# A hybrid encoder layer on eight cores: roots and convolutions of the recurrence reordered, and the output copy, the normalisation and the last scaling

## The chip, the cores and the metric

One Trainium2 chip, 8 cores, each of which runs the same program on its own data; cores 0 to 3 are one die, 4 to 7 the other. There is no communication between them. The metric is the device time of the slowest core in microseconds. A core has five engines with a queue each: PE (matrix), DVE (vector), ACT (scalar functions), POOL (general), SP (issues transfers). They meet only in semaphores.

## The reference

```
hn = rms_norm(x, mix_norm);  q, k, v, xr, xg = split(hn @ w_in)
q, k = rope(rms_norm(q)), rope(rms_norm(k))            # 8 query heads, 2 key heads, width 64
y_attn = softmax(q k^T / 8) v                          # bidirectional, 4096 tokens
xc = conv4(xr) + conv_b                                # depthwise
a = exp(8 * sigmoid(xc wa + ba) * log_sigmoid(lam));  u = sqrt(1 - a*a) * sigmoid(xc wx + bx) * xc
hr = scan_forward(a[0], u[0]) + scan_backward(a[1], u[1]);  y_lru = hr * gelu(xg)
h = x + concat(rms_norm(y_attn), rms_norm(y_lru)) @ w_out
h = h + square(relu(rms_norm(h) @ w_up)) @ w_down
h = h + sigmoid(rms_norm(h) @ w_ple_gate) * (p @ w_ple_proj)
out = rms_norm(h)
```

Batch 4, 4096 tokens, width 1024, one layer. A core takes half of a sequence (2048 own tokens) as queries and for the MLP, and computes keys, values and the recurrent branch's input for all 4096.

## The kernel before

All activations lie with channels on the 128 partitions and tokens along the free axis. The kernel has four stages. **Input:** the combined projection, in blocks of 512 tokens. **Recurrence:** convolutions, gates, roots and scans. **Attention with work beside it:** 512 steps of exponentials in 256 pairs, and from pair 20 on the units of the output projection and the MLP put into slots, one list per pair. **LAST:** the units that are left once attention is over.

**Recurrence.** There are 4 groups of 128 channels (cc) and 24 gates (GATES), six per cc: the backward direction over four pieces of 1024 tokens, then the forward one over the two own pieces. Gate g uses the convolution CONV_OF[g]: in each cc pieces 0, 1, 2, 3, 3, 2. A convolution (conv on PE, two halves of 10 matmuls with diagonal weights in dg) is summed with its bias by DVE (xc) and cast to bf16 by POOL (xcb); xc and xcb have four buffers each. A gate is 2 + 2 matmuls of 512 columns on PE (gate), two tanh on ACT into la and li (gate), an exponential of la (decay), and DVE's product of li and xc (gmul). ROOTS = 4 gates make a batch: ACT loads the square-root table, and for each gate squares la into one of three lr buffers (square, which waits for the product of three gates before) and takes the root (root_of). DVE multiplies (mul), scans (scan, tensor_tensor_scan of 1024) and, for forward pieces, adds both directions into YLF. la and li have N_SET = 6 sets; gate g waits for scan g - 6.

The order on PE is the list STEPS. PSUM is used as four pairs of banks in turn: each gate half (g, ty) and each convolution takes the next pair (HOLDERS, pair_of) and waits until the one four places before has been emptied, by ACT for a gate, by DVE for a convolution. The order on ACT is gate(g), for g a multiple of 4 the roots of the batch before, then decay(g). The order on DVE is gmul(g), the convolutions of CONVS_AFTER[g], and of_batch, which spreads the products and scans of the batch before over the next four g.

**Attention.** Step n has two score matmuls of 512 columns for two heads (qk), one exponential of 1024 columns on ACT into PT[n % 4] (exp), and value and denominator matmuls for a pair of steps (pv): 8 value matmuls with 32 columns of V each into bank 4, 4 with ones into bank 5. After 16 pairs the sums of four heads' 512 queries are complete: ACT copies bank 4 out (sums_out), DVE transposes bank 5 in 32 x 32 blocks, adds the two halves (four additions of 16 columns on 32 partitions), takes reciprocals, transposes back and multiplies (normalise), POOL squares (y_sq). Four such units make one block tb of 512 tokens; assq(tb) sums the squares on PE, ACT makes the root, DVE scales (yan). The block ends are at pairs 64, 128, 192, 256.

On PE at a pair that is a multiple of 16 the slot's units come ahead of pv. The units are out, up, down (4 parts each), pgate and proj for d = 0 to 7, hssq (sum of squares and root) and fin (final scaling). A unit leaves its sum in bank 6 or 7 in turn and waits until ACT or DVE has emptied it. At pair 128 the slot has pgate 4 and proj 3 of block 0, at 129 pgate 5 and proj 4, at 130 assq 1 and pgate 6; pairs 192 to 194 have the same of block 1. pgate is multiplied by the root on DVE (gz), goes through tanh on ACT, and is combined with proj and added to H on DVE; POOL squares H for the next norm.

**Tail.** For block 3, ACT writes each H slice times the final gain to fgh as it comes, POOL squares it, PE sums the squares, ACT loads the logarithm table and makes the root, and DVE and POOL multiply four slices each, which SP stores by turns.

## Time and profile before

| | us |
|---|---|
| median of 3 runs | 1427.59 |
| fastest run | 1427.20 |
| profiled execution | 1426.44 |
| its span on the slowest core (4) | 1424.9 |
| spans of the other cores | 1418.9 to 1423.1 |
| PE busy | 1228.1 |
| ACT busy | 908.9 |
| DVE busy | 613.5 |
| POOL busy | 464.0 |

The time of a run is that of its slowest core with what lies around the span, here 1.5 us. Busy times overlap, and each is a sum over stages with different limits. In the stretches below all times are microseconds from the start of the span on core 4.

### The profile page before, as it was taken

What the parts mean: (1) busy time and instruction counts of PE and PEld (TensorE: products, weight loads), DVE (VectorE), ACT (ScalarE), POOL (GpSimd) and SP (SyncE); (2) the same over time, 40 slices, a digit from 0 to 9 for tenths busy, and PEclk for the clock granted to TensorE, in tenths of its full rate; (3) what the DMA queues carried; (4) which work ended last, traced back from release to release, by engine and by line L of the source; (5) the groups of instructions that cost most, each with busy time, mean ns of one, the idle gap of its engine ahead of it and who ended that gap; (6) DMA issues with size and microseconds to landing.
All of it is one profiled execution on the core that took longest, in us unless ns stands there. A gap on an engine that the chain in (4) does not pass through costs nothing.

```text
span 1424.9 us, 35742 instructions; the slowest of 8 cores (1418.9 to 1424.9 us)
## 1 busy us (share of the span) xinstructions
PE 1228.1 (86%) x13643; PEld 520.5 (37%) x13688; DVE 613.5 (43%) x898; ACT 908.9 (64%) x1122; POOL 464.0 (33%) x461
## 2 busy tenths in 40 slices
PE   3799998657277768999998999999889999999995
PEld 1355553212022223344433344443334443444442
DVE  1578774888851212322215342221624321364216
ACT  4444567988999998656667766667677677230014
POOL 1445541111002203432213743221464321236314
PEclk9899999977589999999999999999999999999998
DMA  8722559999910060332221342522124242354431
GB/s 187 143 38 38 79 70 118 104 113 109 113 21 1 1 207 32 98 112 99 90 100 52 98 149 91 179 91 91 60 68 150 91 149 91 119 161 175 152 141 60
DMA packets 45235, 144.03 MB, mean 101 GB/s; under 512 B 13456, under 2 KB 22800, under 8 KB 34192
## 3 DMA queue, kind: packets, MB, share of 16 engines
q1 hardware_dynamic: 32480, 110.29, 22.8%
q0 software_dynamic: 12592, 31.46, 18.4%
q8 instruction: 115, 1.88, 0.5%
q14 instruction: 48, 0.39, 0.1%
HBM read 164.81 MB, written 29.36 MB: 136 GB/s over the span
## 4 chain that ended last, share of the span: by engine, by line
PE 69%; ACT 13%; issue 7%; DVE 7%; DMA 2%; POOL 1%; DVEq 0%; ACTq 0%; SPq 0%; POOLq 0%
PE ps L676 69%; ACT PT L999 7%; ACT lr L999 2%; ACT L1006 1%; ACT la L999 1%; DMA xT<-xT 1%; DMA tabS<-ropeS 1%; DVE HF L1477 1%; DVE gz L1298 1%; DVE xc L1295 0%; DVE gz L1292 0%; DVE li L1298 0%; DVE H L1298 0%; ACT li L999 0%; DVE fgh L1292 0%
## 5 line engine op out<-in xcount | busy, mean ns | idle before, releaser
L999 ACT ACTIVATE PT<-ps,misc 128x1024 bf16<-128x1024 f32 x512 | 537.2, 1121 | 190.7 <-PE ps L676 190.6
L676 PE MATMUL ps<-hb,ring 128*32 128x512 bf16 (+1 forms) x3646 | 230.0, 384 | 10.2 <-DVE gz L1292 9.5
L676 PE MATMUL ps<-AT,ring 128*32 128x512 bf16 (+1 forms) x3033 | 232.8, 379 | 0.5 <-issue 0.2
L676 PE MATMUL ps<-QT,KT 64*128 64x512 bf16 x1024 | 171.7, 390 | 68.7 <-ACT PT L999 63.2
L676 PE MATMUL ps<-PT,VX 128*32 128x512 bf16 x3072 | 217.7, 389 | 0.1
L483 POOL TENSOR_TENSOR AT<-rl 128x512 bf16<-128x512 f32 x128 | 137.8, 1078 | 182.3 <-DVE rl L1295 181.8
L1295 DVE TENSOR_SCALAR rl<-ps 128x512 f32<-128x512 f32 x128 | 88.1, 690 | 205.4 <-PE ps L676 202.1
L1292 DVE TENSOR_TENSOR gz<-ps,rr 128x512 f32<-128x512 f32 x64 | 44.2, 691 | 276.7 <-PE ps L676 274.6
L676 PEld LDWEIGHTS ps<-AT,ring 128*32 128x32 bf16 (+1 forms) x3040 | 106.3, 97 | 115.0 <-issue 1.5
L676 PEld LDWEIGHTS ps<-hb,ring 128*32 128x32 bf16 (+1 forms) x3648 | 103.6, 98 | 118.8 <-issue 20.8
L676 PEld LDWEIGHTS ps<-QT,KT 64*128 64x128 bf16 x1024 | 38.8, 94 | 201.0 <-issue 200.5
L676 PEld LDWEIGHTS ps<-PT,VX 128*32 128x32 bf16 x3072 | 60.9, 96 | 123.8 <-issue 95.2
L676 PE MATMUL ps<-xT,winf 128*128 128x512 bf16 x371 | 93.2, 394 | 11.7 <-DVE winf L1295 6.0
L483 POOL TENSOR_TENSOR sqn<-H 128x512 f32<-128x512 f32 x49 | 51.0, 1041 | 158.0 <-DVE H L1292 125.8
L676 PE MATMUL ps<-XR,dg 128*128 128x512 bf16 x316 | 80.9, 408 | 10.2 <-ACT la L999 9.7
L999 ACT ACTIVATE hbl<-H,prm 128x512 bf16<-128x512 f32 x16 | 11.3, 720 | 105.9 <-DVE H L1292 105.9
L483 POOL TENSOR_TENSOR ysq<-y 128x512 bf16<-128x512 f32 x16 | 17.5, 1096 | 173.0 <-DVE y L1292 173.0
L676 PE MATMUL ps<-hbl,ring 128*128 128x512 bf16 x313 | 70.0, 379 | 0.5
L676 PE MATMUL ps<-xcb,wbd 128*128 128x512 bf16 x92 | 30.7, 434 | 43.9 <-ACT la L999 23.5
L578 POOL CAST xcb<-xc 128x1024 bf16<-128x1024 f32 x16 | 25.4, 1586 | 120.4 <-DVE xc L1295 120.4
L676 PE MATMUL ps<-winq,xT 128*128 128x256 bf16 (+1 forms) x380 | 62.5, 314 | 0.3
L676 PEld LDWEIGHTS ps<-xT,winf 128*128 128x128 bf16 x384 | 37.5, 101 | 51.7 <-issue 17.5
(136 smaller groups left out, 1447.4 us busy)
## 6 DMA issues: line engine op xcount, KB each, us to landing
ring<-wbf SPq DMA_DIRECT2D x80, 1024.0 KB, 4.8
wbf<-wst POOLq DMA_DIRECT2D x20, 1024.0 KB, 103.3
H<-xT SPq DMA_DIRECT2D x4, 2048.0 KB, 13.3
xT<-xT POOLq DMA_DIRECT2D x7, 1024.0 KB, 10.6
out<-H SPq DMA_DIRECT2D x24, 256.0 KB, 7.0
wsq<-w_in SPq DMA_DIRECT2D x8, 384.0 KB, 8.5
wsf<-w_in SPq DMA_DIRECT2D x8, 256.0 KB, 8.9
wsg<-w_in SPq DMA_DIRECT2D x8, 256.0 KB, 9.2
```

The costliest lines, as they stand in the source:

```text
L483: return e.tensor_tensor(out=out, in0=in_, in1=in_, op=ALU.mult)
L578: e.tensor_copy(out=xcb[n % 4].full(), in_=xc[n % 4].full()).then_inc(s_xcb, 1)
L676: return e.matmul(out, lhsT=lhsT, rhs=rhs, start=start, stop=stop)
L999: return e.activation(out=out, in_=in_, func=func, **kw)
L1006: e.preload_act_table_set(TABLES[names[0]])
L1292: return e.tensor_tensor(out=out, in0=in0, in1=in1, op=op)
L1295: return e.tensor_scalar(out=out, in0=in0, scalar1=s1, scalar2=None, op0=op0)
L1298: return e.scalar_tensor_tensor(out=out, in0=in0, scalar=scalar, in1=in1, op0=op0, op1=op1)
L1477: e.tensor_tensor_scan(out=o_, data0=a_, data1=u_, initial=init, op0=ALU.mult, op1=ALU.add).then_inc(s_scan, 1)
```

## The change

On ACT, roots(b - 1) stand ahead of gate 4b instead of behind it. The convolutions get a new order: two of them (CONVS_BESIDE_ROOTS) go into DVE's first part of a batch, between its products and scans, and on PE ahead of the gate of the next batch that FIRST_GATES names; 0, 1, 2, 3, 8 and 9 stand alone. In PE's list a conv's two halves now stand together. In attention, the value matmuls of the four 32-partition groups alternate between the halves of PT, with the rows of w_out and of the gain ag put to match on the host. sums_out moves behind the pair's second exponential. The transpose of the denominators (denominators) is split off normalise, and the slot's first unit stands between the two; the additions are two, on 64 partitions each. POOL's y_sq moves a slot later, but at block ends a slot earlier. In the tail, ACT takes the last square and has its table loaded behind the last tanh, and DVE does all eight products.

```diff
--- before.py
+++ after.py
@@ -80,17 +80,17 @@
 N_SET = 6
 ROOTS = 4
 
-CONV_WITH = {g_: {2: 4 * (g_ // 6) + 4, 3: 4 * (g_ // 6) + 5, 5: 4 * (g_ // 6) + 6, 0: 4 * (g_ // 6) + 3}[g_ % 6]
-             for g_ in range(2, 20) if g_ % 6 in (2, 3, 5, 0)}
-CONVS_AFTER = {1: [2, 3], **{g_: [c_] for g_, c_ in CONV_WITH.items()}}
-
-STEPS = [("conv", 0, 0), ("conv", 0, 1), ("conv", 1, 0), ("conv", 1, 1), ("gate", 0, 0), ("gate", 0, 1), ("gate", 1, 0), ("gate", 1, 1),
-         ("conv", 2, 0), ("conv", 2, 1), ("conv", 3, 0), ("conv", 3, 1)]
-for g_ in range(2, 24):
-    if g_ in CONV_WITH:
-        STEPS += [("gate", g_, 0), ("conv", CONV_WITH[g_], 0), ("gate", g_, 1), ("conv", CONV_WITH[g_], 1)]
-    else:
-        STEPS += [("gate", g_, 0), ("gate", g_, 1)]
+CONVS_BESIDE_ROOTS = {1: (4, 5), 2: (6, 7), 3: (10, 11), 4: (12, 13), 5: (14, 15)}
+FIRST_GATES = {1: 1, 2: 0, 3: 1, 4: 1, 5: 0}
+CONVS_AFTER = {1: [3], 9: [8], 10: [9]}
+
+STEPS = [("conv", n_, half_) for n_ in range(3) for half_ in range(2)]
+for g_ in range(24):
+    b_ = g_ // ROOTS
+    if b_ and g_ % ROOTS == FIRST_GATES[b_]:
+        STEPS += [("conv", n_, half_) for n_ in CONVS_BESIDE_ROOTS[b_] for half_ in range(2)]
+    STEPS += [("gate", g_, 0), ("gate", g_, 1)]
+    STEPS += [("conv", n_, half_) for n_ in CONVS_AFTER.get(g_, []) for half_ in range(2)]
 STEP = {s_: k_ for k_, s_ in enumerate(STEPS)}
 HOLDERS = [s_ for s_ in STEPS if s_[0] == "gate" or s_[2] == 0]
 HOLDER = {s_: k_ for k_, s_ in enumerate(HOLDERS)}
@@ -392,7 +392,7 @@
     s_r, s_yan, s_hb, s_at, s_h2, s_gz, s_h3, s_o = (sem("s_r"), sem("s_yan"), sem("s_hb"), sem("s_at"), sem("s_h2"),
                                                     sem("s_gz"), sem("s_h3"), sem("s_o"))
 
-    s_hs, s_fg, s_op = [sem(f"s_hs{k}") for k in range(3)], sem("s_fg"), sem("s_op")
+    s_hs, s_fg = [sem(f"s_hs{k}") for k in range(3)], sem("s_fg")
 
     def own(blk):
         return blk < 4
@@ -463,11 +463,9 @@
                     stores(tb - 1)
                 if i == 11 and 1 <= tb < 3:
                     x_load(tb + 1)
-            for k in range(4):
+            for k in range(8):
                 e.wait_ge(s_o, 24 + k + 1)
-                e.dma_start(out=out_v[:, 2 * k, 3 * 512:4 * 512], in_=fgh[2 * k].full()).then_inc(d_out, 16)
-                e.wait_ge(s_op, k + 1)
-                e.dma_start(out=out_v[:, 2 * k + 1, 3 * 512:4 * 512], in_=fgh[2 * k + 1].full()).then_inc(d_out, 16)
+                e.dma_start(out=out_v[:, k, 3 * 512:4 * 512], in_=fgh[k].full()).then_inc(d_out, 16)
             e.wait_ge(d_out, 32 * 16)
 
 
@@ -647,21 +645,16 @@
             def proj(tb, d):
                 if d == 0 and not added(tb, 2):
                     e.wait_ge(s_fp, USE["hssq", tb, 1] + 1)
-                e.wait_ge(s_h3, 8 * tb + d + 1)
-                h_sq(tb, d, 2)
-
-            def hssq(tb, k):
-
-                if tb == 3 and k == 2:
-                    e.wait_ge(s_r, ROOT["hssq", tb, 2])
-                    e.wait_ge(s_fg, 8)
-                    for d in range(1, 8, 2):
-                        e.tensor_tensor(out=fgh[d].full(), in0=fgh[d].full(), in1=rr[1].full(), op=ALU.mult).then_inc(s_op, 1)
-
-            todo = {"lssq": lssq, "out": out, "up": up, "down": down, "proj": proj, "hssq": hssq}
+                if (tb, d) != (3, 7):
+                    e.wait_ge(s_h3, 8 * tb + d + 1)
+                    h_sq(tb, d, 2)
+
+            todo = {"lssq": lssq, "out": out, "up": up, "down": down, "proj": proj}
             for m in range(PAIRS + 3):
-                if m >= 17 and (m - 17) % 16 == 0:
-                    y_sq((m - 17) // 16)
+                if m >= 64 and m % 64 == 0:
+                    y_sq(m // 16 - 1)
+                elif m >= 18 and m % 16 == 2 and (m - 2) % 64:
+                    y_sq((m - 18) // 16)
                 for u in SLOTS[m] if m < PAIRS else []:
                     if u[0] in todo:
                         todo[u[0]](*u[1:])
@@ -793,9 +786,9 @@
 
                         e.wait_ge(s_ua, u)
                     for h in range(4):
-                        vo = ((kt + k) % 4) * 192 + 128 * (h // 2) + 32 * (h % 2)
+                        vo = ((kt + k) % 4) * 192 + 128 * (h % 2) + 32 * (h // 2)
                         mm(PS(4, 0, [[1, 512]], p0=32 * h, np_=32), VX[kt // 4].c(vo, vo + 32),
-                           PT[(n + k) % 4].c(512 * (h // 2), 512 * (h // 2) + 512), kt + k == 0, kt + k == 31)
+                           PT[(n + k) % 4].c(512 * (h % 2), 512 * (h % 2) + 512), kt + k == 0, kt + k == 31)
                 if kt == 0 and u >= 1:
 
                     e.wait_ge(s_ud, u)
@@ -1165,14 +1158,14 @@
 
             e.wait_ge(s_msc, 1)
             for g in range(24):
+                if g and g % ROOTS == 0:
+                    roots(g // ROOTS - 1)
                 if g != 1:
                     gate(g, 0)
                     gate(g, 1)
                 if g == 0:
                     gate(1, 0)
                     gate(1, 1)
-                if g and g % ROOTS == 0:
-                    roots(g // ROOTS - 1)
                 decay(g)
             roots(24 // ROOTS - 1)
 
@@ -1258,11 +1251,16 @@
                 e.wait_ge(s_fd, EMPTIED[USE["pgate", tb, d]][1])
                 table("tanh")
                 act(gz[d % 2].full(), gz[d % 2].full(), AF.Tanh, scale=0.5).then_inc(s_gz, 1)
+                if (tb, d) == (3, 7):
+                    table("ln")
 
             def proj_after(tb, d):
                 if tb == 3:
 
                     e.wait_ge(s_h3, 8 * tb + d + 1)
+                    if d == 7:
+                        e.wait_ge(s_hs[2], squares_until(3, 2) - 1)
+                        act(SQ_[3].c(7 * 512, 8 * 512), H[1].c(7 * 512, 8 * 512), AF.Square).then_inc(s_hs[2], 1)
                     act(fgh[d].full(), H[1].c(d * 512, (d + 1) * 512), AF.Copy, scale=prm.c(P_FG + d, P_FG + d + 1)).then_inc(s_fg, 1)
 
             todo = {"lssq": lssq, "assq": assq, "hssq": hssq}
@@ -1271,10 +1269,10 @@
             for m in range(PAIRS + 1):
                 if m < PAIRS:
                     exp(2 * m)
+                if m < PAIRS:
+                    exp(2 * m + 1)
                 if m and m % 16 == 0:
                     sums_out(m // 16 - 1)
-                if m < PAIRS:
-                    exp(2 * m + 1)
 
                 for u in (SLOTS[m - 1] if m else []) + (LAST if m == PAIRS else []):
                     if before and before[0] in after:
@@ -1487,17 +1485,34 @@
             def of_batch(b, k):
 
                 g = ROOTS * b
-                for do, i in (((mul, 0), (mul, 1), (scan, 0), (mul, 2), (scan, 1)), ((mul, 3),), ((scan, 2), (scan, 3)), ())[k]:
-                    do(g + i)
+                if k == 0:
+                    first, second = CONVS_BESIDE_ROOTS.get(b + 1, (None, None))
+                    mul(g)
+                    if first:
+                        conv(first)
+                    mul(g + 1)
+                    scan(g)
+                    if second:
+                        conv(second)
+                    mul(g + 2)
+                    scan(g + 1)
+                elif k == 1:
+                    mul(g + 3)
+                elif k == 2:
+                    scan(g + 2)
+                    scan(g + 3)
 
             conv(0)
             conv(1)
+            conv(2)
             for g in range(24):
+                if g >= ROOTS and g % ROOTS == 0:
+                    of_batch(g // ROOTS - 1, 0)
                 gmul(g)
                 for n in CONVS_AFTER.get(g, []):
                     conv(n)
                 if g >= ROOTS:
-                    of_batch(g // ROOTS - 1, g % ROOTS)
+                    of_batch(g // ROOTS - 1, g % ROOTS + 1)
             for k in range(ROOTS):
                 of_batch(24 // ROOTS - 1, k)
 
@@ -1509,15 +1524,15 @@
                     tt(YLF[cc].c(lo, hi), YLF[cc].c(lo, hi), GX[cc].c(lo, hi), ALU.mult).then_inc(s_yg, 1)
 
 
+            def denominators(u):
+                e.wait_ge(s_pv, 16 * u + 16)
+                e.transpose(out=dn[u % 2].full(), in_=PS(5, 0, [[1, 512]])).then_inc(s_ud, 1)
+
             def normalise(u):
                 d_ = dn[u % 2]
-                e.wait_ge(s_pv, 16 * u + 16)
-                e.transpose(out=d_.full(), in_=PS(5, 0, [[1, 512]])).then_inc(s_ud, 1)
                 e.wait_ge(s_ud, u + 1)
-                for i in range(4):
-                    lo = 32 * (i // 2)
-                    q.on(tt(ds.c(0, 16, p0=32 * i, np_=32), d_.v(0, [[32, 16]], p0=lo, np_=32),
-                            d_.v(0, [[32, 16]], p0=64 + lo, np_=32), ALU.add))
+                for lo in (0, 64):
+                    q.on(tt(ds.c(0, 16, p0=lo, np_=64), d_.v(0, [[32, 16]], np_=64), d_.v(0, [[32, 16]], p0=64, np_=64), ALU.add))
                 e.wait_ge(q.sem, q.n)
                 sync(e.reciprocal(out=ds.full(), in_=ds.full()))
                 sync(e.transpose(out=d_.v(0, [[32, 16], [1, 32]]), in_=ds.v(0, [[1, 16], [0, 32]])))
@@ -1605,17 +1620,21 @@
                     e.wait_ge(s_r, ROOT["hssq", tb, 2])
                     e.wait_ge(s_h3, 8 * tb + 8)
                     e.wait_ge(s_fg, 8)
-                    for d in range(0, 8, 2):
+                    for d in range(8):
                         tt(fgh[d].full(), fgh[d].full(), rr[1].full(), ALU.mult).then_inc(s_o, 1)
 
             todo = {"lssq": lssq, "assq": assq, "out": out, "up": up,
                     "down": down, "pgate": pgate, "proj": proj, "hssq": hssq, "fin": fin}
             for m in range(PAIRS + 2):
+                us = [u for u in SLOTS[m] if u[0] in todo] if m < PAIRS else []
                 if m and m % 16 == 0:
+                    denominators(m // 16 - 1)
+                    if us:
+                        todo[us[0][0]](*us[0][1:])
                     normalise(m // 16 - 1)
-                for u in SLOTS[m] if m < PAIRS else []:
-                    if u[0] in todo:
-                        todo[u[0]](*u[1:])
+                    us = us[1:]
+                for u in us:
+                    todo[u[0]](*u[1:])
             for u in LAST:
                 if u[0] in todo:
                     todo[u[0]](*u[1:])
@@ -1680,10 +1699,12 @@
     ag = np.zeros((128, 4), np.float32)
     for hh in range(8):
         head = (hh % 2) * 4 + hh // 2
-        ag[64 * (hh % 2):64 * (hh % 2) + 64, hh // 2] = attn_g[head]
+        for half in range(2):
+            lo = 64 * half + 32 * (hh % 2)
+            ag[lo:lo + 32, hh // 2] = attn_g[head, 32 * half:32 * half + 32]
     w_out = f(inp["w_out"])[0]
-    wo_rows = np.concatenate([np.arange(((hh % 2) * 4 + hh // 2) * 64, ((hh % 2) * 4 + hh // 2) * 64 + 64)
-                              for hh in range(8)] + [np.arange(512, 1024)])
+    wo_rows = np.concatenate([np.arange((4 * s + g) * 64 + 32 * half, (4 * s + g) * 64 + 32 * half + 32)
+                              for g in range(4) for half in range(2) for s in range(2)] + [np.arange(512, 1024)])
     w_out_p = np.ascontiguousarray(w_out[wo_rows])
 
     wst = np.zeros((20, 128, 4096), np.float32)
```

## Rows read from the trace of the kernel before

**Rows 1.** stretches: length, busy us (count) of PE, PEld, DVE, ACT, POOL, clock, DMA

```profile
sum 164.20, PE 96.43 PEld 37.76 DVE 130.93 ACT 139.98 POOL 24.34; mean PE 13.78 PEld 5.39 DVE 18.70 ACT 20.00 POOL 3.48
...
252.10:403.90 151.80, 83.42 (x339) 30.12 (x342) 132.27 (x86) 134.57 (x129) 19.50 (x11) 0.75 0.95 108
...
750.00:830.00 80.00, 71.61 (x1108) 29.72 (x1112) 37.19 (x56) 58.61 (x67) 44.81 (x39) 0.98 0.21 71
...
985.00:1062.00 77.00, 64.47 (x924) 25.14 (x920) 31.06 (x46) 57.68 (x66) 36.80 (x33) 0.93 0.18 64
```

**Rows 2.** the page's shares of the chain that ended last

```profile
PE 69%; ACT 13%; issue 7%; DVE 7%; DMA 2%; POOL 1%; DVEq 0%; ACTq 0%; SPq 0%; POOLq 0%
```

**Rows 3.** timeline of ACT: start, us, engine, line, op, out<-in, count [idle before <-releaser]

```profile
252.13 1.28 ACT L1006 ACT_TABLE_LOAD   x1
...
255.34 1.04 ACT L999 ACTIVATE lr<-lr 128x1024 f32<-128x1024 f32 x1
...
261.13 1.28 ACT L1006 ACT_TABLE_LOAD   x1
...
263.57 1.09 ACT L999 ACTIVATE la<-ps,misc 128x1024 f32<-128x1024 f32 x1
...
265.56 1.24 ACT L999 ACTIVATE la<-la,misc 128x1024 f32<-128x1024 f32 x1
```

**Rows 4.** timeline of DVE in the recurrence

```profile
256.55 1.22 DVE L1292 TENSOR_TENSOR li<-li,lr 128x1024 f32<-128x1024 f32 x1 [3.00 <-ACT lr L999]
...
259.58 2.28 DVE L1477 TENSOR_TENSOR_SCAN HF<-la,li 128x1024 f32<-128x1024 f32 x1
...
267.10 1.28 DVE L1295 TENSOR_SCALAR xc<-ps,prm 128x1024 f32<-128x1024 f32 x1
```

**Rows 5.** timeline of PE in the recurrence

```profile
217.89 8.81 PE L676 MATMUL ps<-XR,dg 128*128 128x512 bf16 x40 [0.23 <-issue]
...
265.02 3.64 PE L676 MATMUL ps<-XR,dg 128*128 128x512 bf16 x10 [7.75 <-ACT la L999]
```

**Rows 6.** timeline of POOL in the recurrence

```profile
273.36 2.90 POOL L578 CAST xcb<-xc 128x1024 bf16<-128x1024 f32 x1 [2.94 <-DVE xc L1295]
```

**Rows 7.** timeline of ACT at the first output copy

```profile
427.83 0.60 ACT L999 ACTIVATE y<-ps 128x512 f32<-128x512 f32 x1 [0.40 <-PE ps L676]
```

**Rows 8.** timeline of DVE at the first block end in PE's stretch

```profile
765.79 2.12 DVE L1292 TENSOR_TENSOR ds<-dn 32x16 f32<-32x16 f32 x4
...
769.87 0.68 DVE L1292 TENSOR_TENSOR gz<-ps,rr 128x512 f32<-128x512 f32 x1
770.47 0.68 DVE L1298 SCALAR_TENSOR_TENSOR gz<-gz,ps 128x512 f32<-128x512 f32 x1
```

**Rows 9.** timeline of PE, its longest waits at the two block ends

```profile
770.70 1.91 PE L676 MATMUL ps<-hb,ring 128*32 128x512 bf16 x32 [2.20 <-DVE gz L1292]
...
776.15 1.79 PE L676 MATMUL ps<-ysq,ones 128*32 128x512 bf16 x16 [1.56 <-POOL ysq L483]
...
782.95 0.40 PE L676 MATMUL ps<-hb,ring 128*32 128x512 bf16 x4 [0.61 <-DVE gz L1292]
...
1011.84 3.57 PE L676 MATMUL ps<-hb,ring 128*32 128x512 bf16 x32 [3.17 <-DVE gz L1292]
...
1025.18 3.37 PE L676 MATMUL ps<-hb,ring 128*32 128x512 bf16 x32 [3.56 <-DVE gz L1292]
```

**Rows 10.** timeline of ACT at the root of assq 1

```profile
778.03 0.60 ACT L999 ACTIVATE rra<-ps 128x512 f32<-128x512 f32 x1 [0.58 <-PE ps L676]
```

**Rows 11.** timeline of PE, value and denominator matmuls together

```profile
410.74 0.83 PE L676 MATMUL ps<-PT,VX 128*32 128x512 bf16 x12
```

**Rows 12.** timeline of ACT in the tail; then DVE's instructions on fgh (ns min/median/max)

```profile
1412.14 1.28 ACT L1006 ACT_TABLE_LOAD   x1
1413.43 0.60 ACT L999 ACTIVATE rr<-ps 128x512 f32<-128x512 f32 x1
...
L1292 DVE TENSOR_TENSOR fgh<-fgh,rr x4: 1743/1744/1771, 1415.0 to 1420.0; 128x512 f32<-128x512 f32 x4
```

## The prediction

> **What bounds the kernel now.** I read the chain of waits first [rows 2]: PE carries 69% of it, ACT 13%, DVE 7%. The table of stretches [rows 1] divides the span (227.3 to 391.5, 750 to 830 and so on are us from its start). From 227.3 to 391.5 lies the recurrence: PE 96.4 us busy of 164.2, ACT 140.0, so ACT idles 24.2 us. Attention follows at once. Until about 549 its exponentials run back to back on ACT, then the output projection and MLP beside them fill PE, with 71.6 busy of 80 us from 750 to 830 and 64.5 of 77 from 985 to 1062, 20.9 us of holes around two block ends and hardly any elsewhere. Work of a slot cannot move to another slot, so a microsecond won on ACT before 549, or on PE after it, reaches the end. The tail after 1410 is a chain through all engines [rows 12].
>
> **Part 1, the recurrence.** Removed: nothing. 24 gates, 16 convolutions, 24 roots, 12 table loads, the same casts. Moved: on ACT the roots of batch b stand ahead of gate 4b+4; on PE and DVE convolutions move beside the roots, in pairs. Durations, as distance to the next start where work is back to back: on ACT [rows 3] a gate's two tanh 1.00 each and its decay 1.14, so 3.15 a gate; roots 9.0 from table load to table load and 1.29 for the second load; root 0 is done 4.25 after the first load (255.34 + 1.04 - 252.13). A batch of roots and four gates is 22.9, which ACT cannot undercut. On DVE [rows 4]: conv 1.28, product 1.22 or 1.13 back to back, scan 2.28, each gate product and each final sum 1.14, as the product. On PE a conv is 4.4 warm (8.81 for 40 matmuls, two convs); after 7.75 us of idling the first half took 3.64 instead of 2.2 [rows 5]. A POOL cast is 1.04, or 2.90 beside a DVE product [rows 6].
>
> Start: from 217.9 PE does three convs (to 231.1), gates 0 and 1 (to 233.5, the last behind conv 2's sum), conv 3 (to 237.9); sum and cast end at 240.7; ACT's gate 3 runs 241.1 to 244.3. The roots' first load is then at 244.3, against 252.13.
>
> While ACT does roots, PE has four free PSUM pairs: gate 4b+4 takes two, the convs two. They take 8.7 warm, some 11 cold, and start up to 5 us ahead of the load. DVE goes product, conv, product, scan, conv, product, scan. I followed the four queues through the batches, with these durations. Batch of gates 4 to 7: no ACT idling, 23.0. Gates 8 to 11: conv 7 stands behind product, scan and final sum, so gate 9 waits 1.2; PE waits meanwhile for the cast of conv 7 and comes back cold (2.1 for gate and conv 8), so gate 10 waits 3.4 behind conv 8 and gate 11 2.1 behind conv 9; with gaps 30.3. Gates 12 to 15: 23.0. Gates 16 to 19: two final sums leave DVE 2.6 behind, and the square of gate 15 waits 2.0 for the product of gate 12; 25.1. Gates 20 to 23: gate 21 waits 1.2 for conv 15; 24.2. Loads of roots at 244.3, 267.3, 297.6, 320.6, 345.7, 369.9; the first exponential 10.3 later at 380.2, against 392.8 (load at 391.47). Its other wait, scan 19, ends at 371. So 12.6 less. I take 12, as products beside casts are slower. Ends for it: ACT's whole idle time is 24.2. DVE's bound is nearer: 132.3 busy in 252.1 to 403.9, of which all is still to do when root 0 is done at 248.6, plus convs 4 and 5 (2.5), so it ends at 383.4; from product 20 to there are 15.0, from that product's end to the first exponential some 5; so 373.5 or a gain of 19. The other end is the same waits in every batch (below). POOL's queue holds only casts here; DVE's closing products (9.2 us after 404) are wanted first at slot 20, 20 exponential pairs later. Where the cover of the roots goes, a conv pair costs 8.7.
>
> **Part 2, the end of each 16 pairs.** ACT: the output copy moves behind the second exponential. Four boundaries lie in the stretch that ACT bounds; at each the copy waited 0.40 for PE [rows 7], done by then in the new order: -1.6. PE's next value matmuls wait for the copy, which comes 0.5 after the exponential they wait for anyway, and the next score matmuls are queued ahead of them. Elsewhere the copy is hidden by the slot's matmuls. DVE: transposing the sums, then the slot's first unit, then the rest of the normalisation with two additions for four. Before, the four took 2.12 beside POOL and the slot's gate product started at 769.87 [rows 8], though its matmuls ended at 766.1; PE then idled 2.20, and 3.17 at the next block, and there the 32 matmuls took 3.57 instead of 1.9 as the clock had fallen to its lower level [rows 9]. POOL squares the fourth output a slot earlier, ahead of the residual square, the others a slot later with nobody waiting; assq idled 1.56 for it.
> Naively that is 2.2 + 1.56 + 3.17, and 3.4 for clock, 10.3. But what is late next? At 750 to 830 the chain pgate 5, tanh, two exponentials, table load, root, yan, gate product of pgate 6 stands ahead of the next PE wait (0.61 at 782.95 [rows 9]). pgate 5 comes at 768.5, its gate product at 771.3 behind the projection's two operations (before 772.73, so -1.4); and ACT's 0.58 wait on assq [rows 10] goes: -2.0, the rest turns into waiting there. At 985 to 1062 pgate 5 is 3.2 earlier, its product at 1012.2 instead of 1015.5, and assq did not wait: -3.3. Proj 4 newly waits 0.4 and 1.0 for normalisation, inside these. At other boundaries PE did not idle: nothing. Ends: 0 and 10.3 for the two blocks.
> The value matmuls alternate between the two halves of PT. The denominators already do, and 12 matmuls of both kinds took 0.83 together [rows 11], three times the 0.22 of one [rows 5] and a drain of 0.17: no room for a slower kind. 0. Other rows of ag and w_out are the host's.
>
> **Part 3, the tail.** The last square moves from POOL (1.04) to ACT, about 0.6 as any 512-column one, so its matmul starts 0.44 earlier; the table load that ended at 1413.42 goes behind the last tanh (1408.9), where ACT idled [rows 12]. The root then starts at 1413.0 for 1413.43. The scaling was 4 on DVE at 1744 ns beside 4 on POOL; 8 alone on DVE are 0.60 apart (769.87 to 770.47 in [rows 8]), 4.9 for 6.8. SP issues its eight copies 0.60 apart, behind no other queue. With the 0.44 the last product ends 2.3 earlier, and the last copy no longer follows a second wait: -0.3. Sum -2.6. Ends: -0.4 if eight copies can't follow each other faster than before, -3.2 if they all start at once.
> The page ScalarE: Activation LUTs (What ACT_TABLE_LOAD costs) of the Trainium skill puts 1380 ns of drain on each load of 1283. By that the load taken off the tail would bring 1.4 more and the estimate would be 1404.7; here the root followed the load by 10 ns [rows 12], and the row decides.
>
> **Sum**: 12 + 1.6 + 2.0 + 3.3 + 2.6 = 21.5. The profiled execution took 1426.4 (span 1424.9), so 1404.9; the median shown is 1427.6, 1.2 above it: **1406.1**.
>
> **Rivals.**
> A, the recurrence gains half: products slowed by casts, cold convs as after 7.75 us of idling in each batch. DVE is the tightest after ACT (its floor above). Each batch 1.3 longer: gain 5.5, 1412.6. 0.13.
> B, boundaries pay nothing on PE: the rra and yan chain takes all. For it: PE waited 3.56 behind yan at the later block [rows 9]. Against: pgate 5 heads it. 1406.1 + 5.3 = 1411.4. 0.08.
> C, convs beside the roots run wholly at the lower of the clock's two levels (1.2 instead of 2.4 GHz): PE stands idle before them, the stretch's mean granted clock is 0.75 [rows 1], and after 7.75 us of idling the first half was slow, but the next took 2.32. A conv is then 8.7 long: gate 8 waits 3.4, gates 10 and 11 5.4 and 5.5 behind their convs, others 4.6 more: recurrence -1, so 1417.1. 0.05.
> TensorE: Matmul & The Clock Gate (Loop structure matters more than you think) in the Trainium skill says matmuls behind long waits run cold. By that rule C is the outcome; the trace agrees for first halves only.
> D, slower than before: the second conv's sum, behind product, scan and sum on DVE, ends past what gate 4b+5 needs (13.4 after the load) in every batch, and PE goes cold each time. The price is the batch of gates 8 to 11, 30.3, five times: 151.5 against 130.3 from first to last roots' load, less the 7.8 won at the start: +13.4, and with the rest 1427.6 + 13.4 - 9.5 = 1431.5. Ahead of it is only that three pairs are wanted later than that. It decides where a batch exceeds 29.5. 0.05.
> E, to the floor: recurrence 19, both blocks 10.3, tail 3.2: 1393.5, or partly, 1397. 0.09.
> That the change does nothing would show as unchanged holes; its queues differ, so that is in B.
>
> **Numbers.** The forecast has 0.60, 1400 to 1412: its own terms move by 4 (recurrence), 2 and 1. The range 1398 to 1418 takes in A, B and C and leaves out D and most of E. Faster by over 2% (below 1399; 2% is about what a measurement of this kernel can tell from no change): 0.10, most of E. Slower by over 2% needs 1456, beyond D: 0.01. Within: 0.89.
>
> **What would show it.** Roots' loads at the times above, the first exponential near 380; a longer batch for gates 8 to 11 with ACT waiting for PE; no copy waiting 0.40 at 415; no PE wait of 2 to 3 us for the gate product at the block ends, but waits behind yan remaining; from the last root to the end of the span 9.1 us for 11.5. It is wrong if ACT waits on products in most batches, or if PE's holes at the blocks are as long as before.

## The result, and the profile after

The median over four runs is 1415.56 us (1414.13 to 1416.41) against 1427.2 to 1427.6 before: a ratio of 0.9916 with a 95% interval of 0.9892 to 0.994. That is 12.0 us less, where 21.5 were forecast (1406.1, range 1398 to 1418). The time lies in the range, far from the likeliest value, and inside the 2% that was called the limit of what can be told; the interval of this comparison is in fact a quarter of a per cent to each side. Some executions of every kernel take 14 us or more longer, with a lower granted clock on two or more cores; two of the four of the kernel before were such (1498.72 and 1591.92) and are left out here.

The first rows of the page after, and the shares of its chain that ended last:

```profile
span 1414.4 us, 35753 instructions; the slowest of 8 cores (1405.3 to 1414.4 us)
...
PE 1233.0 (87%) x13688; PEld 520.0 (37%) x13688; DVE 610.4 (43%) x870; ACT 907.1 (64%) x1123; POOL 457.6 (32%) x456
...
PE 69%; ACT 13%; issue 7%; DVE 7%; DMA 2%; POOL 1%; DVEq 0%; ACTq 0%; SPq 0%; POOLq 0%
```

PE still leads the chain with the same 69% [rows 2]. The shares tell nothing of where 12 us came from. The stages do. The table gives the time between two marks, as a mean over the eight cores of each trace, so that the spread of the cores (1405.3 to 1414.4) drops out. The marks: the first matmul of conv 0, the first exponential, the squares' matmul of assq (ysq 0, 1, 2), the first output matmul of a block (GX), the last root (ln), the end.

| from, to | before | after | forecast of the difference | measured |
|---|---|---|---|---|
| start, conv 0 | 214.7 | 214.3 | 0 | -0.4 |
| conv 0, first exponential (recurrence) | 175.5 | 169.2 | -12.0 | **-6.3** |
| first exponential, ysq 0 | 151.4 | 148.4 | -1.6 | **-3.0** |
| ysq 0, GX 0, last hssq of block 0 | 206.3 | 207.2 | 0 | +0.9 |
| first block end: to ysq 1, to GX 1 | 25.6 + 11.4 | 22.3 + 16.0 | -2.0 | **+1.3** |
| GX 1, last hssq of block 1 | 203.9 | 203.1 | 0 | -0.8 |
| second block end: to ysq 2, to GX 2 | 26.7 + 13.4 | 23.6 + 16.3 | -3.3 | **-0.1** |
| GX 2, ysq 3, ln | 381.1 | 380.0 | -0.4 | -1.1 |
| ln, end | 11.6 | 9.8 | -2.2 | **-1.8** |

The differences sum, but for rounding, to the -11.4 of the mean span (1421.6 to 1410.2). So half of the recurrence's gain is missing, and all of the two block ends', while the first boundaries gave twice their forecast. (A single core differs: core 4 of before took 174.9 in the recurrence. The cores differ most at the second block end: together its two parts are 38.2 to 41.6 before, with 41.6 on core 4, whose rows the prediction read, and 39.1 to 40.7 after.)

**The recurrence after.** Timeline of ACT on core 3, as in [rows 3]: the roots' first table loads, the waits of over 1.9 us, the first exponentials:

```profile
245.87 1.28 ACT L999 ACT_TABLE_LOAD   x1
...
268.83 1.28 ACT L999 ACT_TABLE_LOAD   x1
...
278.72 1.28 ACT L999 ACT_TABLE_LOAD   x1 [0.91 <-PE ps L669]
...
285.65 1.11 ACT L992 ACTIVATE la<-ps,misc 128x1024 f32<-128x1024 f32 x1 [2.39 <-PE ps L669]
...
292.28 1.12 ACT L992 ACTIVATE la<-ps,misc 128x1024 f32<-128x1024 f32 x1 [3.39 <-PE ps L669]
...
297.47 1.11 ACT L992 ACTIVATE la<-ps,misc 128x1024 f32<-128x1024 f32 x1 [1.94 <-PE ps L669]
...
300.73 1.28 ACT L999 ACT_TABLE_LOAD   x1
...
323.70 1.28 ACT L999 ACT_TABLE_LOAD   x1
...
333.23 1.06 ACT L992 ACTIVATE lr<-la 128x1024 f32<-128x1024 f32 x1 [3.39 <-DVE li L1290]
...
350.17 1.28 ACT L999 ACT_TABLE_LOAD   x1
...
367.33 1.11 ACT L992 ACTIVATE la<-ps,misc 128x1024 f32<-128x1024 f32 x1 [2.52 <-PE ps L669]
...
376.88 1.28 ACT L999 ACT_TABLE_LOAD   x1
...
387.16 4.13 ACT L992 ACTIVATE PT<-ps,misc 128x1024 bf16<-128x1024 f32 x4
```

The six loads stand where the prediction's walk put them only for a while. It had 244.3, 267.3, 297.6, 320.6, 345.7, 369.9. The first is 1.6 late (1.4 of it behind conv 0), as a table load between the two function sets of the first gates (1.28) was left out. The batches then took 22.96, 31.90, 22.97, 26.47 and 26.71 for 23.0, 30.3, 23.0, 25.1 and 24.2. The long second batch was foreseen, three waits for PE included (2.39, 3.39, 1.94 for 1.2, 3.4, 2.1). So was the line at 333.23, the square of gate 15 that waits for the product of gate 12: 3.39 for 2.0. In the last batch gate 21 waits 2.52 for PE at 367.33 where 1.2 were forecast, and the table load ahead of gate 20 waits 1.13.

The same stretch on DVE, the start of a batch, and POOL's casts beside it:

```profile
273.25 1.23 DVE L1290 TENSOR_TENSOR li<-li,lr 128x1024 f32<-128x1024 f32 x1 [0.67 <-ACT lr L992]
274.39 1.28 DVE L1293 TENSOR_SCALAR xc<-ps,prm 128x1024 f32<-128x1024 f32 x1
275.59 1.22 DVE L1290 TENSOR_TENSOR li<-li,lr 128x1024 f32<-128x1024 f32 x1
276.72 3.12 DVE L1475 TENSOR_TENSOR_SCAN HF<-la,li 128x1024 f32<-128x1024 f32 x1
```

```profile
275.86 1.84 POOL L576 CAST xcb<-xc 128x1024 bf16<-128x1024 f32 x1 [15.78 <-DVE xc L1293]
...
293.83 2.84 POOL L576 CAST xcb<-xc 128x1024 bf16<-128x1024 f32 x1 [9.43 <-DVE xc L1293]
```

Each conv's sum is followed at once by a product and a scan. POOL casts the sum beside these, in 1.84 instead of 1.04, and the scan takes 3.12 instead of 2.28 [rows 4]. Ten scans of the 24 do. The conv's sum itself and the products keep their 1.28 and 1.22.

The rows look as if cast and DVE instruction took turns, so that who is stretched depends on who comes second. The cast at 275.86 starts beside a product, runs until 0.89 behind that product's end at 276.81, and the scan issued at 276.72 pays 0.84. The cast at 293.83 starts beside a scan of 293.56: that scan keeps 2.28, the cast takes 2.84 and the next scan 2.80. Beside a conv's sum neither is longer: in e7 below (core 0) a sum at 270.50 took 1.27 and the cast at 270.77 took 1.04.

**The block end after.** Timeline of all engines, core 3, with the two gate products and what lies between:

```profile
760.59 1.90 PE L669 MATMUL ps<-hb,ring 128*32 128x512 bf16 x32
...
764.65 0.69 DVE L1290 TENSOR_TENSOR gz<-ps,rr 128x512 f32<-128x512 f32 x1 [0.17 <-DVE H L1296]
...
765.69 1.05 PE L669 MATMUL ps<-ysq,ones 128*32 128x512 bf16 x16 [0.28 <-DVE gz L1290]
...
765.97 2.10 ACT L992 ACTIVATE PT<-ps,misc 128x1024 bf16<-128x1024 f32 x2
...
768.09 1.28 ACT L999 ACT_TABLE_LOAD   x1
...
769.39 0.60 ACT L992 ACTIVATE rra<-ps 128x512 f32<-128x512 f32 x1
...
770.82 2.74 DVE L1296 SCALAR_TENSOR_TENSOR yan<-y,prm,rra 128x512 bf16<-128x512 f32 x4 [3.18 <-ACT rra L992]
773.48 0.68 DVE L1290 TENSOR_TENSOR gz<-ps,rr 128x512 f32<-128x512 f32 x1
...
774.31 3.60 PE L669 MATMUL ps<-hb,ring 128*32 128x512 bf16 x32 [3.56 <-DVE gz L1290]
```

The squares' matmul waits only 0.28 at 765.69 where it waited 1.56 [rows 9]. But the next gate product, that of pgate 6, comes at 773.48, behind yan, and PE waits 3.56 for it before pgate 7. The windows of the same core show the price behind that wait (the third last number of a row is the granted clock, 0.50 being the lower of the two levels, 1.2 of 2.4 GHz):

```profile
757.00:774.00 17.00, 12.09 (x192) 4.63 (x183) 12.62 (x18) 11.91 (x14) 8.17 (x8) 0.97 0.15 58
774.00:778.00 4.00, 3.69 (x34) 1.38 (x36) 1.45 (x3) 1.91 (x2) 2.15 (x2) 0.50 0.00 0
```

The 32 matmuls at 774.31 took 3.60 where 32 warm ones took 1.90 at 760.59.

### The profile page after: what moved, and what is told of

Read it like the earlier page. It is cut to its first block, busy times and chain, and to the rows that moved or that the text cites. A ratio compares the mean times of both kernels' runs of the same rounds, so it can differ in the third digit from the quotient of the medians.

```text
span 1414.4 us, 35753 instructions; the slowest of 8 cores (1405.3 to 1414.4 us)
## 1 busy us (share of the span) xinstructions
PE 1233.0 (87%) x13688; PEld 520.0 (37%) x13688; DVE 610.4 (43%) x870; ACT 907.1 (64%) x1123; POOL 457.6 (32%) x456
## 4 chain that ended last, share of the span: by engine, by line
PE 69%; ACT 13%; issue 7%; DVE 7%; DMA 2%; POOL 1%; DVEq 0%; ACTq 0%; SPq 0%; POOLq 0%
PE ps L669 69%; ACT PT L992 7%; ACT la L992 2%; DMA xT<-xT 1%; ACT L999 1%; ACT lr L992 1%; DVE HF L1475 1%; DMA tabS<-ropeS 1%; DVE xc L1293 1%; DVE gz L1296 1%; DVE H L1296 1%; DVE gz L1290 0%; DVE li L1290 0%; POOL xcb L576 0%; DVE li L1296 0%
## 5 line engine op out<-in xcount | busy, mean ns | idle before, releaser
L669 PE MATMUL ps<-xT,winf 128*128 128x512 bf16 x384 | 95.3, 395 | 10.5 <-DVE winf L1293 6.0
L669 PE MATMUL ps<-XR,dg 128*128 128x512 bf16 x320 | 75.1, 395 | 6.6 <-ACT la L992 6.3
L992 ACT ACTIVATE hbl<-H,prm 128x512 bf16<-128x512 f32 x16 | 11.4, 721 | 106.2 <-DVE H L1290 106.2
```

Source lines behind the costliest of these rows:

```text
L669: return e.matmul(out, lhsT=lhsT, rhs=rhs, start=start, stop=stop)
L992: return e.activation(out=out, in_=in_, func=func, **kw)
```

## The experiments

Two theories on the recurrence. **Contention**: casts beside products and scans stretch both and make DVE late. **Order**: DVE has too much in front of ACT's square, or PE too little, whatever the casts cost. On the block ends at first: the **split** brings the squares early and puts the gate product behind yan; its rival: what matters is yan's place before the gate product alone. Each kernel is a short edit; the times named are stages as in the table.

**One part of the change at a time.** e1: the kernel before with the recurrence part alone. e2: with the attention part alone. e3: with the tail alone.

> The kernel before with the recurrence's part of the change alone. Theory 1: in the changed kernel the stretch from the first convolution to the first exponential was 169.1 us against 174.9 to 175.7 before on every core, and this part carries it whole: the same 169.1 here, all later stretches as before, and 6 us less in all (a ratio of 0.9955). Rival: the recurrence's gain is lost or doubled later, because attention and the MLP meet other transfers or another clock phase: the total then differs from 6 by more than 3 us and a later stretch shows it.

> The kernel before with the attention part alone: output copy behind the second exponential, denominators split from the normalisation, two additions, order of the value matmuls, place of POOL's squares. Theory 1: the stretch from the first exponential to assq 0 is 3 us shorter; from hssq to assq at both block ends 3 to 4 us shorter; but from assq to the next block's first output matmul 3.6 to 4.3 us longer, as the gate product still stands behind the four yan products. Sum 2 to 4 us less in all. Rival: the loss after assq in the changed kernel came from the shifted recurrence; then this kernel has assq to output matmul at 11 to 12 us as before and gains 9 or more.

> The kernel before with the tail's part alone. Theory 1: from the last group of squares on PE to the last root 1.1 us less, from there to the end of the span 1.8 to 2.4 less (eight products on DVE alone in 4.9 for 6.8): 2 to 3.5 us in all. Rival: the last copies are bound by the stores themselves, so the end of the span moves by less than 1 us though the products end 2 us earlier.

| | total, ratio to before | recurrence | to ysq 0 | first block end | second | ln to end |
|---|---|---|---|---|---|---|
| e1 | 1.0001 [0.9947, 1.0055] | 169.1 | 151.5 | 25.5 + 11.8 | 26.5 + 14.0 | 11.7 |
| e2 | 1.0006 [0.9942, 1.0071] | 175.4 | 148.3 | 22.5 + 15.6 | 23.0 + 16.0 | 11.6 |
| e3 | 0.9980 [0.9918, 1.0041] | 175.2 | 151.4 | 25.6 + 11.1 | 26.3 + 13.9 | 10.0 |

The totals of all executions scatter too much to decide anything (intervals of half a per cent to each side). Without the longer ones that the section on the result names, the medians are 1426.3 for the kernel before, run beside them (17 executions), 1421.2 for e1 (5), 1423.4 for e2 (5) and 1424.1 for e3 (6): 5.1, 2.9 and 2.3 less, 10.3 together. (In e3's trace cores 6 and 7 reach conv 0 some 18 us late; behind it their stages are as on the others.)

The stages tell the same. Recurrence, early boundaries and tail move in their own part by what they move in the whole. The block ends change by 0.3 or less in e1 and e3, and in e2 take 38.1 and 39.0 for 37.0 and 40.1 before and 38.3 and 40.0 after: the attention part alone accounts for the first end's loss, and it does not gain the 2.0 and 3.3 of the forecast. At the second end the parts add up to within 1 us only, no more than the cores of one kernel differ there.

**e5, e6: the casts.** In e5 the casts of conv 4 to 15 convert 16 of 1024 columns (the rest of the gates' input is stale). In e6 each is followed by a full-sized copy of another tile into an unused one, so that POOL is busy again while nobody waits for it.

```diff
-  e.tensor_copy(out=xcb[n % 4].full(), in_=xc[n % 4].full())
+  nc_ = 1024 if n < 4 else 16
+  e.tensor_copy(out=xcb[n % 4].c(0, nc_), in_=xc[n % 4].c(0, nc_))
```

> The changed kernel, but the casts of convolutions 4 to 15 copy 16 of 1024 columns (the gates of later batches then read old values in the rest; the work left out is these casts alone). Theory 1 (POOL's casts beside DVE's products and scans take back what the order should bring): scans fall from 3.12 to 2.28 us, and the stretch from first convolution to first exponential from 169.1 to 158 to 162. Rival (the order on DVE's queue and PE's clock after its holes decide): 166 or more, and the batch of gates 8 to 11 stays above 29 us (31.9 now).

> As e5_small_casts, and after each small cast POOL makes a copy of the full size (1024 columns, from a constant into a buffer nobody reads). PE then gets its operand early but DVE meets a copy as before. Theory 1a (what costs is that products and scans are slower beside a cast): scans take 3.12 again and at least half of the gain of e5 goes. Theory 1b (what costs is the 1.84 us until PE may read the cast): the gain of e5 stays, within 1.5 us.

e5: 1407.28 us, recurrence 163.0, 6.2 less: far past the rival's 166, if just short of the 158 to 162 expected. The scans of DVE in e5, by form (count, busy us, mean ns, idle before):

```profile
L1476 DVE TENSOR_TENSOR_SCAN HF<-la,HF,li 128x1024 f32<-128x1024 f32 x8 | 18.8, 2347 | 0.3 <-DVE HF L1476 0.3
L1476 DVE TENSOR_TENSOR_SCAN HF<-la,li 128x1024 f32<-128x1024 f32 x8 | 18.3, 2284 | 0.0
```

Every scan is back at 2.28 or 2.35, and the batch of gates 16 to 19 took 22.96 for 26.47 (the square of gate 15 no longer waits), that of gates 20 to 23 25.0 for 26.7. The batch of gates 8 to 11 kept 30.96 of its 32.0: it is long by order, not by casts. e6: 1413.32, recurrence 166.4, so 3.4 of the 6.2 are lost again with POOL busy though nobody waits for it. The contention falls on other instructions: in e6 the copies start beside a scan (at 254.04 beside the scan of 253.95, core 1), take 3.03 to 3.09, the scans keep 2.3 and a gate product or final sum behind them pays (1.99 at 260.73 and 1.81 at 279.31 for 1.2). The batches tell the two costs of a cast apart. That of gates 16 to 19 took 25.85 in e6, so 2.9 of its 3.5 come back by slower DVE work alone. That of gates 20 to 23 took 25.25, so only 0.2 of its 1.7 come back: there it is the cast's own end that counts, for which PE waits.

**e7, e9: DVE's order.** e7 puts both convs of a batch in front of the second product; e9 does so only where the next batch's convs are named ahead of its first gate (FIRST_GATES is 0: the batches of gates 8 to 11 and 20 to 23), with e4's edit, below, too.

```diff
   mul(g)
   if first:
       conv(first)
+  if second and FIRST_GATES[b + 1] == 0:   # e7: without this condition
+      conv(second)
   mul(g + 1)
   scan(g)
-  if second:
+  if second and FIRST_GATES[b + 1]:        # e7: gone
       conv(second)
```

> The changed kernel, but DVE does both convolutions of a batch right after the first product (product, conv, conv, product, scan, product, scan). Theory 2 (the second convolution's sum stands behind product, scan and final sum, so gates 9 and 21 wait for its cast): the batch of gates 8 to 11 falls from 31.9 to 26 or less, that of 20 to 23 from 26.7 to 24 or less, from first convolution to first exponential 159 to 165 instead of 169.1; only half the casts meet a product or scan. Rival (DVE is full, the order only moves the wait to the roots, which wait for products): less than 2 us, with ACT waiting for DVE's product in front of the third or fourth square of a batch.

> The changed kernel with the gate product ahead of yan (e4), and both convolutions after the first product only in the batches of gates 8 to 11 and 20 to 23; in the others the second stands where the change put it. Theory 3 (DVE's queue is the limit of the recurrence, so a batch that ends early on ACT is paid back in the next): the batch of gates 8 to 11 takes 27.3 and that of 20 to 23 23.3 as in e7, but that of 12 to 15 again 26.5 to 28 instead of 23.0; first convolution to first exponential 165 to 167.5. Rival (only e7's changed order in the other batches brought their stalls): 23.0 and 26.5 remain there and the stretch is 161 to 162.

e7: 1413.72, ratio 0.9905 [0.9886, 0.9925], recurrence 167.4. The batch of gates 8 to 11 fell from 32.0 to 27.3 and the last from 26.7 to 23.3, but gates 12 to 15 rose from 23.0 to 27.6 and 16 to 19 from 26.5 to 27.5. That is 1.8 less in all, as the rival had it, not the 4 to 10 of the theory. The waits of ACT in the recurrence of after and of e7 (total, times, longest):

```profile
ACT la L992 <- PE ps L669: 10.2, 4, 3.4
ACT lr L992 <- DVE li L1290: 3.4, 1, 3.4
```

```profile
ACT la L992 <- PE ps L669: 6.1, 3, 2.2
ACT lr L992 <- DVE li L1290: 5.4, 3, 4.5
ACT la L992 <- DVE HB L1475: 2.1, 1, 2.1
```

So the order trades waits for PE (10.2 for 6.1) against waits for DVE (3.4 for 7.5): DVE is full at the start of a batch, and who waits for it is a matter of order. e9 takes each batch's better order: recurrence 165.2, total 1401.16, ratio 0.9814 [0.9796, 0.9831]. Its batch of gates 12 to 15 took 25.4, between the 23.0 of the rival and the 26.5 or more of the theory, and that of 16 to 19 took 27.5 as in e7, so a batch that ends earlier is in part paid for in the next ones.

**e10, e13: who brings the squares early.** e10 is the kernel after with the slot's unit behind normalise again. e13 is the kernel after with POOL's squares in the slots of before.

```diff
 e10:                                  e13:
-  if us: todo[us[0][0]](...)         -  if m >= 64 and m % 64 == 0: y_sq(m // 16 - 1)
   normalise(m // 16 - 1)             -  elif m >= 18 and m % 16 == 2 and (m - 2) % 64: ...
-  us = us[1:]                        +  if m >= 17 and (m - 17) % 16 == 0: y_sq((m - 17) // 16)
```

> The changed kernel, but the slot's first unit stands behind the normalisation again (denominators and normalise back to back on DVE, still two additions). Theory: the split alone shortens hssq to assq, and what it wins is lost behind yan. So hssq to assq goes back from 22.3 to 24.5 to 25.6 and from 23.7 to 26 to 27 us, assq to the first output matmul from 16.0 and 16.3 to 11 to 13.5; both stretches together within 1.5 us of the changed kernel's. Rival (the loss behind assq comes from the copy's or POOL's new place): assq to output matmul stays at 15 or more, and this kernel is 4 us or more slower than the changed one.

> The changed kernel with POOL's squares of the attention outputs in the slots of the kernel before. Theory: it is their new place at block ends that brings assq 3 us earlier, and the chain over ACT's root, exponentials and yan to the gate product that keeps the end: hssq to assq goes back to 24.5 to 25.6 us (22.3 now; 25.6 before), assq to output matmul to 11 to 13 (16.0 now), the sum of the two within 1.5 us. Rival (the copy behind the exponential or the two additions do it): hssq to assq stays below 23.

e10: 1414.37; the block ends take 22.7 + 15.2 and 23.6 + 14.5. The squares are nearly as early as with the split and most of the loss behind them stays, so the theory of the split fell. It brings nothing at the first end (37.9 for 38.3, a difference that comes from one core) and costs 1.9 at the second (38.1 for 40.0, with every core below every core of after); no run here tells why it costs there and not at the first. e13: 1409.76; 25.0 + 11.2 and 25.8 + 12.2, so the block ends together are 36.2 and 38.0 for 38.3 and 40.0. POOL's new place brings the squares 2.7 and 2.1 us early and makes each block end 2 us longer. Without it, in e13, the block ends gain 0.8 and 2.1 against the kernel before. Why a block end is longer with it shows in e13's timeline (core 0):

```profile
763.14 1.49 POOL L481 TENSOR_TENSOR ysq<-y 128x512 bf16<-128x512 f32 x1
...
764.78 1.05 PE L667 MATMUL ps<-ysq,ones 128*32 128x512 bf16 x16 [2.92 <-POOL ysq L481]
...
765.64 3.27 PE L667 MATMUL ps<-hb,ring 128*32 128x512 bf16 x32
...
767.36 2.74 DVE L1294 SCALAR_TENSOR_TENSOR yan<-y,prm,rra 128x512 bf16<-128x512 f32 x4 [3.63 <-ACT rra L990]
...
770.02 0.69 DVE L1288 TENSOR_TENSOR gz<-ps,rr 128x512 f32<-128x512 f32 x1
...
770.85 1.91 PE L667 MATMUL ps<-hb,ring 128*32 128x512 bf16 x32
```

Set this beside the rows of after. The chain of exponentials or squares, root, yan, gate product has the same length in both: the 32 matmuls of pgate 7 start 3.49 behind yan's start in after (774.31 - 770.82) and 3.49 in e13 (770.85 - 767.36), and yan's start follows the normalised y's product (762.06 in after, 758.51 in e13) by 8.76 and 8.85. What differs is where PE idles. In e13 it idles 2.92 ahead of the squares, and the slow matmuls (3.27 at 765.64) run while the chain is under way anyway; at 770.85 it need not wait and runs 1.91. In after PE has done the squares and idles ahead of pgate 7: the slow matmuls (3.60, then 1.04 for 0.61 and 1.33 for 0.83) stand on the path, 1.7 + 0.4 + 0.5 = 2.6 us. From y's product to GX 1 are 19.72 in after (core 3) and 17.15 in e13 (core 0): 2.6 less.

**e4, e11, e12, e8, e15: the gate product ahead of yan.** e4 lets DVE do the gate product of the slot's pgate before the four yan. e11 is the same edit in the kernel before. e12 is e4 with two units instead of one ahead of normalisation at block ends. e8 is e4 with e7, e15 is e9 with e12.

```diff
+  if us and us[0][0] == "assq" and us[0][1] in (1, 2) and us[1][0] == "pgate":
+      us = [us[1], us[0]] + us[2:]
   for u in us:
       todo[u[0]](*u[1:])
```

> The changed kernel, but at the ends of blocks 0 and 1 DVE does the gate product of pgate 6 ahead of the four yan products. Theory 1 (the holes at the block ends were only moved to the place behind yan): PE's wait of 3.56 us before pgate 7 goes, with the low clock after it; from assq to the first output matmul 11.5 to 12.5 us instead of 15.6 to 16.4, 7 to 9 us less than the changed kernel in all. Rival (the chain of root and exponentials on ACT bounds it): the wait comes back in front of the output matmuls, which need yan, and less than 3 us are won.

> The kernel before, with DVE's gate product of pgate 6 ahead of the four yan products at the ends of blocks 0 and 1. Theory: there PE lost its time ahead of assq, so only the wait behind yan goes: 0 to 1 us in block 0 (11.4 from assq to output matmul, which stays at 11 or more) and about 1.2 of 13.4 on average in block 1. Rival (the order behind assq is what both kernels lack): 4 us in each, as in e4.

> The changed kernel with the gate product ahead of yan (e4), and at block ends two units of the slot (pgate 4 and proj 3) ahead of the normalisation on DVE. Theory: PE's wait of 1.01 us before proj 4 goes, but the squares for assq come 1.5 us later; hssq to assq then stays within 1 us of 22.3 and 23.2, as only the place of the wait changes. Rival (proj 4's wait is on PE's path and the squares have room): 1 us less in each.

> The changed kernel with both orders: gate product ahead of yan, and both convolutions after the first product. If the two are independent: the stretch after each assq as in e4 (11.2 and 12.2 us), the recurrence as in e7, and 9 us plus the gain of e7 less than the changed kernel, some 1400 us; if the earlier recurrence moves attention into another phase, a later stretch gives part of it back.

> The changed kernel with e9's places of the convolutions and the gate product ahead of yan, and pgate 4 and proj 3 ahead of the normalisation (e12). Independent: 165.2 us from first convolution to first exponential, 21.7 and 22.3 to assq, 10.7 and 11.7 behind it, 2.5 us less than e9's kernel, about 1398.5 us. If the two interfere, a stage table shows it.

e4's timeline at the same place (core 0):

```profile
766.43 0.69 DVE L1290 TENSOR_TENSOR gz<-ps,rr 128x512 f32<-128x512 f32 x1 [0.85 <-PE ps L669]
...
768.50 1.91 PE L669 MATMUL ps<-hb,ring 128*32 128x512 bf16 x32
...
768.75 2.74 DVE L1296 SCALAR_TENSOR_TENSOR yan<-y,prm,rra 128x512 bf16<-128x512 f32 x4 [1.64 <-ACT rra L992]
```

PE takes pgate 7 at 768.50 with no wait and warm. The block ends take 22.3 + 11.2 and 23.2 + 12.2, so 4.8 and 4.1 less behind the squares, as the theory had it; the total is 1408.79 (0.9846 [0.9766, 0.9927]), near 7 less than after. In the kernel before the same edit brings 1.0 and 2.3 at GX (e11, 1423.25): it pays most once nothing else is late. e12, 1403.14 in one run, brings 0.6 + 0.5 and 1.0 + 0.5 beyond e4, close to the rival's 1 us in each. e8: 1404.93 (0.9838 [0.9821, 0.9855]), with e7's 167.4 in the recurrence and e4's 11.2 and 12.2 behind the squares: the two edits are independent. **e15: 1399.59 us (1399.53 to 1401.18), ratio 0.9805 [0.9788, 0.9823]**: 28 us under the kernel before and 16 under the one after, with 164.9 in the recurrence and 21.9 + 10.7 and 22.3 + 11.7 at the block ends.

**e14: the output copy at its old place** in the kernel after, ahead of the second exponential.

> The changed kernel with the output copy between the two exponentials as before. Theory: from the first exponential to assq 0 the four waits of 0.40 us for PE return, so 1.5 to 3 us more than the 148.4 of the changed kernel; hssq to assq and assq to output matmul stay at 22.3 and 16.0 within 0.7 us. Rival (the copy's place is what moves assq at block ends): hssq to assq goes to 24 or more.

1420.47 us in one run. First exponential to ysq 0: 152.0 for 148.4, so +3.6; the block ends as in after. The copy's place is the whole gain before ysq 0.

## Why the prediction was right or wrong

**Recurrence, forecast -12, measured -6.3: mis-sized.** The mechanism was right: ACT's roots ahead of the next gate, full batches of 23.0 where DVE keeps up, one long batch with three waits for PE. Two terms failed. The step "I take 12, as products beside casts are slower" allowed 0.6 for the casts; they cost 6.2 by e5. The walk itself held the scan at 2.28, with the row of a scan that has no cast beside it, and took the cast of [rows 6] to stand beside a product. It stood beside a scan, and the trace of before had the price in the next instruction (DVE, core 4):

```profile
275.53 2.87 DVE L1477 TENSOR_TENSOR_SCAN HB<-la,HB,li 128x1024 f32<-128x1024 f32 x1
```

This scan took 2.87 for the 2.34 of the one ahead of it. What I had not done is ask for each cast which DVE instruction it falls on: the new order puts a product and a scan behind every conv. On core 4 the 24 scans took 56.7 in all before; on core 3 they take 64.2 after.

The other term is the table load of the first gates, 1.3. With it the walk's 162.3 becomes 163.6, and e5, where the casts take 0.99 and no scan is stretched, measured 163.0; with the 6.2 it becomes 169.8, for 169.2 measured. That the sum fits so well is in part luck: e5's batches took 30.96, 22.97 and 25.02 where the walk had 30.3, 25.1 and 24.2.

The page GPSIMD Engine Reference (Specifications, SBUF interfaces) of the Trainium skill says that GpSimd and VectorE share their way to SBUF and slow each other when VectorE reads two SBUF inputs; the trace agrees in that the conv's sum, with a PSUM input, keeps 1.28 with a cast beside it in e7 and the scan goes from 2.28 to 3.12. Rival A came nearest, with a gain of 5.5 and 1412.6 in total, but not by its own terms: it had products slowed and cold convs in each batch, and the scans were slowed and two of the five pairs of convs ran cold.

**Boundaries of the early stretch, forecast -1.6, measured -3.0: right in place, half the size.** I counted the four waits of the copy on PE at 0.40 [rows 7]. ACT's waits between 395 and 545 in e14 and in the kernel after (total, times, longest) show what else there was:

```profile
ACT PT L992 <- PE ps L669: 3.4, 5, 0.9
ACT y L992 <- PE ps L669: 1.6, 4, 0.4
```

```profile
ACT PT L992 <- PE ps L669: 1.6, 3, 0.8
```

The copy's 1.6 in four waits is gone, and the exponentials wait 1.6 in place of 3.4: with the copy behind both, PE has the next scores ready. Together 3.4, of the 3.6 that e14 measures. The term that was left out is the wait of the exponentials.

**Block ends, forecast -2.0 and -3.3, measured +1.3 and -0.1: wrong sign.** The step that failed first: "pgate 5 comes at 768.5, its gate product at 771.3 behind the projection's two operations". The gate product followed pgate 5's start by 4.06 (760.59 to 764.65) for the 2.8 forecast, as normalisation then stood ahead of the projection's two operations. That is a term of a us. The larger one is missing: I had written that the chain root, yan, gate product was next and that "the rest turns into waiting there", but counted the clock's cost as gone with the waits, although [rows 9] has it behind yan too (3.37 for 32 matmuls behind 3.56). Moving a wait from ahead of the squares to ahead of pgate 7 moved the slow matmuls from the shadow of the chain onto it, 2.6 us; e13 shows it with one edit, e4 takes it away with another. The prediction had named this sign of being wrong, holes of PE as long as before: at the first end they are 1.01, 0.28, 0.36 and 3.56 for 0.39, 2.20, 1.56 and 0.61. At the second end the split's 1.9 (e10) comes in too. The naive sum of 10.3 was not absurd: e15 has 66.6 for the two block ends against 77.1, 10.5 less. The Trainium skill's page TensorE: Matmul & The Clock Gate (Loop structure matters more than you think) says that matmuls after long waits run cold. I used it for rival C, the convs, which did not come: a pair beside the roots took 8.8 or, after idling, 10.5, for 8.7 and 11 forecast. It bore on the block ends, where the trace agrees with 3.60 for 1.90.

**Tail, forecast -2.6: right on six cores of eight.** The table has -1.8 behind ln and -1.1 ahead of it; of the latter e3, with the tail alone, shows 0.7 and e2, with the attention part alone, 0.5. Timeline of ACT, DVE and SP's queue in the tail after, core 3:

```profile
1401.23 1.28 ACT L999 ACT_TABLE_LOAD   x1
...
1403.76 0.63 ACT L992 ACTIVATE sql<-H 128x512 bf16<-128x512 f32 x1 [0.51 <-DVE H L1296]
...
1405.21 0.60 ACT L992 ACTIVATE rr<-ps 128x512 f32<-128x512 f32 x1 [0.21 <-PE ps L669]
...
1406.77 4.90 DVE L1290 TENSOR_TENSOR fgh<-fgh,rr 128x512 f32<-128x512 f32 x8 [3.16 <-ACT rr L992]
1407.53 4.54 SPq L468 DMA_DIRECT2D out<-fgh  x8
```

The load stands behind the last tanh at 1401.23, eight products take 4.90, their copies follow one by one, and from the root's start at 1405.21 to the end of the span are 9.2 us (9.1 forecast). Cores 6 and 7 took 11.3, with the same products and copies but 4.5 from the last copy's issue to the end where core 3 took 2.3; no view tells why.

**The value matmuls**, forecast 0: 12 of both kinds take 0.83 as before [rows 11]. **The chances**: the forecast's own range, 1400 to 1412 at 0.60, does not hold 1415.56. The wider one does, because it left room for A (0.13) or B (0.08). Both losses came together, which no rival had: 5.7 in the recurrence (A: 6.5) and 6.5 at the block ends (B: 5.3), and that the time stayed in the range owes 1.4 to the early boundaries, by luck. Those chances were too small for two rivals of which each had a row for it.

**Open.** From ysq 0 to the end of block 0 takes 0.9 longer, and after GX 1 0.8 less, with no edit there. In the first of the two a core takes about 206 or 207.6, one core of eight the latter before and six after; no run tells what decides it. Nor does one tell why the split costs at the second block end alone.

## What to carry to other kernels

When an order puts a GpSimd operation right behind a VectorE one that feeds it, look at which VectorE instructions run beside it and next after it, and price these, not only the cast. When a wait moves along a chain, ask not only how long it becomes but whether the cold matmuls behind it now stand on the chain: an early idle stretch in the shadow can be cheaper than a late one of the same length. Compare parts by stages, as a mean over the cores, where totals scatter by half a per cent.
